# Fold weights in four loads, and VectorE's order in the first group of each sequence

## The edit

The fold's weights come in four loads of two blocks of 128 columns each, where they came in two loads of four blocks, and TensorE waits for each load ahead of its two blocks. In the first group of a sequence other than the first, VectorE divides pair 0's sums ahead of the averages of windows 2 (`window(n, 0, ...)`) and 4 (`window(n, 1, ...)`); before, the first of those stood ahead of the sums. In the first group of each sequence the four gate products stand behind pair 1's sums; before, they stood behind pair 0's.

```diff
-    w_ut = din("w_ut", [128, 2, 4, 512])
+    w_ut = din("w_ut", [128, 4, 4, 256])
...
-            sp.dma_start(out=stg_pw, in_=pool_w).then_inc(d_fold, 16)
-            sp.dma_start(out=stg_ut[:, 0], in_=w_ut[:, 0]).then_inc(d_fold, 16)
-            sp.dma_start(out=stg_ut[:, 1], in_=w_ut[:, 1]).then_inc(d_fold2, 16)
+            sp.dma_start(out=stg_pw, in_=pool_w).then_inc(d_fold[0], 16)
+            for part in range(4):
+                sp.dma_start(out=stg_ut[:, part], in_=w_ut[:, part]).then_inc(d_fold[part], 16)
...
-                pe.wait_ge(d_fold, 32)
                 for kc in range(8):
-                    if kc == 4:
-                        pe.wait_ge(d_fold2, 16)
+                    if kc % 2 == 0:
+                        pe.wait_ge(d_fold[kc // 2], 16 if kc else 32)
                     if kc >= 4:
                         pe.wait_ge(v_fold, kc - 3)
                     for g in range(4):
                         m = pe.matmul(banks[FOLD_BANK[kc % 4]][:, g * 128:(g + 1) * 128],
-                                      lhsT=stg_ut[:, kc // 4, g, kc % 4 * 128:kc % 4 * 128 + 128],
+                                      lhsT=stg_ut[:, kc // 2, g, kc % 2 * 128:kc % 2 * 128 + 128],
                                       rhs=stg_pw[:, g, :], start=True, stop=True)
                     m.then_inc(p_fold, 1)
...
                 if n > 0:
                     n_win = window(n, 2, 1, n_win)
-                    n_win = window(n, 0, 2, n_win)
+                    if tg:
+                        n_win = window(n, 0, 2, n_win)
...
-                    if pair == 0:
-                        if n > 0:
-                            n_win = window(n, 1, 3, n_win)
+                    if pair == 0 and n > 0:
+                        if tg == 0:
+                            n_win = window(n, 0, 2, n_win)
+                        n_win = window(n, 1, 3, n_win)
+                    if pair == (0 if tg else 1):
                         pool_gate(n, 3, 1)
                         pool_gate(n, 2, 2)
                         pool_gate(n, 0, 3)
```

More of the change, by code:

```diff
@@ L226, in build_nc @@
         ones = mats_bf[:, 1, :]
-        stg_ut = Vaug_flat[:, 0:8192].bitcast(F32).rearrange("p (h g d) -> p h g d", h=2, g=4)
+        stg_ut = Vaug_flat[:, 0:8192].bitcast(F32).rearrange("p (h g d) -> p h g d", h=4, g=4)
         stg_uq = xres[:].rearrange("p t c -> p (t c)")[:, 1024:4096].rearrange("p (k c) -> p k c", k=4)
@@ L238, in build_nc @@
         d_wout = sem("d_wout")
-        d_fold, d_fold2, d_wuq, d_wukv = sem("d_fold"), sem("d_fold2"), sem("d_wuq"), sem("d_wukv")
+        d_fold, d_wuq, d_wukv = [sem(f"d_fold{i}") for i in range(4)], sem("d_wuq"), sem("d_wukv")
         d_x = [sem("d_x0"), sem("d_x1")]
@@ L1172, in _laid_out @@
     w_kr = w["w_in"][:, 768:832].reshape(8, 128, 64).transpose(1, 0, 2)
-    w_ut = w["w_in"][:, 1344:1856].reshape(2, 512, 4, 128).transpose(3, 0, 2, 1)
+    w_ut = w["w_in"][:, 1344:1856].reshape(4, 256, 4, 128).transpose(3, 0, 2, 1)
     heads = np.arange(768).reshape(4, 192)
```

## The computation

```python
def pool_branch(u, pool_w, pool_scale):            # windows 2, 4, 8, 16, one for each group of 128 channels
    cs = concatenate([0, cumsum(u, axis=1)])
    means = [(cs[:, hi, g] - cs[:, lo, g]) / (hi - lo) for g, w in enumerate(POOL_WINDOWS)]   # hi = t+1, lo = max(hi-w, 0)
    pooled = stack(means) - u
    return einsum('bsgc,gcd->bsgd', pooled, pool_w) * pool_scale

def reference(x, ...):
    x_q, x_kv, k_rope, gate_a, u_pool, gate_b = split(x @ w_in)
    y_a = mla_branch(x_q, x_kv, k_rope, ...) * silu(gate_a)      # causal softmax attention, 4 heads
    y_b = pool_branch(u_pool, pool_w, pool_scale) * silu(gate_b)
    mix = concatenate([y_a, y_b]) @ w_out
    return layer_norm(alpha * x + mix)
```

## Baseline

| what | value |
|---|---|
| median of three runs | 1263.38 us (1263.1 to 1288.77) |
| the profiled execution's own time | 1263.62 us |
| span of the slowest core in it (core 3) | 1262.6 us |
| spans of all cores | 1260.8 to 1262.6 us |
| TensorE (PE) busy | 1226.6 us, 97% |
| VectorE (DVE) busy | 797.3 us, 63% |
| ScalarE (ACT) busy | 746.5 us, 59% |
| PE's share of the chain that ended last | 85% |
| PE idle until the fold's weights landed | 13.2 us in two waits |

### Profiler output for the unedited kernel

The page is one execution under the profiler, slowest core; times in us unless marked ns, Lnnn a source line. Parts: engine busy times, 40 slices in busy tenths (PEclk is TensorE's granted clock), DMA queues, the critical chain, the costliest instruction groups (busy, mean ns, idle before and its releaser), DMA issues.

```text
span 1262.6 us, 29348 instructions; the slowest of 8 cores (1260.8 to 1262.6 us)
## 1 busy us (share of the span) xinstructions
PE 1226.6 (97%) x10528; PEld 648.4 (51%) x10528; DVE 797.3 (63%) x1349; ACT 746.5 (59%) x1250; POOL 387.4 (31%) x355
## 2 busy tenths in 40 slices
PE   5999999999999999999999999999999999999996
PEld 4454545546544454644644455464554445455463
DVE  3658576393496848458268685827528786664845
ACT  1555666648555564765754655576665556666483
POOL 5233150420516043050161605015024341603202
PEclk9999999999999999999999999999999999999998
DMA  9965233070060606125033330603304242340401
GB/s 202 194 138 132 46 84 93 2 175 4 19 158 18 158 2 142 36 40 137 2 79 98 68 109 19 158 3 84 93 3 117 60 113 64 77 100 2 124 12 68
DMA packets 28076, 102.00 MB, mean 81 GB/s; under 512 B 3232, under 2 KB 3488, under 8 KB 27168
## 3 DMA queue, kind: packets, MB, share of 16 engines
q1 hardware_dynamic: 21744, 77.08, 20.5%
q0 software_dynamic: 5904, 22.74, 12.5%
q10 hardware_dynamic: 288, 0.30, 0.1%
HBM read 89.30 MB, written 33.55 MB: 97 GB/s over the span
## 4 chain that ended last, share of the span: by engine, by line
PE 85%; ACT 8%; DVE 3%; issue 2%; DMA 1%; ACTq 0%; DVEq 0%; SPq 0%
PE ps L444 20%; PE pb L444 17%; PE ps L540 9%; PE ps L523 9%; PE pb L523 9%; ACT pT L810 7%; PE pb L590 5%; PE pb L481 4%; PE ps L481 2%; PE pb L654 2%; DMA Vaug<-w_ut 1%; PE pb L448 1%; PE pb L475 1%; PE ps L475 1%; PE pb L471 1%
## 5 line engine op out<-in xcount | busy, mean ns | idle before, releaser
L810 ACT ACTIVATE pT<-ps 128x1024 bf16<-128x1024 f32 x272 | 275.0, 1024 | 41.9 <-PE ps L540 25.1
L444 PE MATMUL ps<-xT,w_in_bf 128*128 128x512 bf16 x1264 | 287.9, 379 | 0.0
L444 PE MATMUL pb<-xT,w_in_bf 128*128 128x512 bf16 x1040 | 244.3, 381 | 0.9 <-DVE w_in_bf L897 0.9
L444 PEld LDWEIGHTS ps<-xT,w_in_bf 128*128 128x128 bf16 x1264 | 121.8, 98 | 138.8 <-issue 1.0
L381 POOL TENSOR_SCALAR_AFFINE_SELECT pT<-pT 128x256 bf16<-128x256 bf16 x32 | 14.6, 456 | 541.5 <-ACT pT L810 541.5
L540 PE MATMUL ps<-qn,Kn 64*128 64x512 bf16 (+3 forms) x1280 | 165.8, 345 | 4.8 <-ACT pT L810 4.8
L444 PEld LDWEIGHTS pb<-xT,w_in_bf 128*128 128x128 bf16 x1040 | 100.2, 98 | 120.5 <-issue 6.0
L590 PEld LDWEIGHTS pb<-Vaug,pT 64*128 64x128 bf16 x3584 | 124.6, 94 | 40.4 <-issue 4.9
L1075 DVE RECIPROCAL rs<-pb 128x4 f32<-128x4 f32 x64 | 11.5, 179 | 208.4 <-PE pb L590 105.1
L590 PE MATMUL pb<-Vaug,pT 64*128 64x129 bf16 x3584 | 142.2, 217 | 0.0
L523 PE MATMUL pb<-w_out_bf,yT 128*128 128x512 bf16 x512 | 120.4, 379 | 0.0
(11 more groups left out here) (131 smaller groups left out, 1788.4 us busy)
## 6 DMA issues: line engine op xcount, KB each, us to landing
xres<-x SPq DMA_DIRECT2D x64, 512.0 KB, 8.5
out<-xres SPq DMA_DIRECT2D x63, 512.0 KB, 4.3
xT<-x_tr POOLq DMA_DIRECT2D x32, 512.0 KB, 10.9
scrX<-positions SPq DMA_DIRECT2D x15, 256.0 KB, 9.2
w_in_bf<-w_in POOLq DMA_DIRECT2D x5, 512.0 KB, 29.0
Vaug<-w_ut SPq DMA_DIRECT2D x2, 1024.0 KB, 13.2
w_out_bf<-w_out POOLq DMA_DIRECT2D x1, 2048.0 KB, 66.4
xres<-w_uq SPq DMA_DIRECT2D x1, 1536.0 KB, 14.9
```

The source lines that it names most:

```text
L444: m = pe.matmul(banks[bank], lhsT=w_in_bf[:, ORDER[i], kc, :], rhs=xT[:, n % 2, kc, :], start=(kc == 0), stop=(kc == 7))
L810: act.activation(out=pT[:, t % RINGED, :], in_=scores[(t + 1) % 2][:], func=AF.Exp, scale=SCALE).then_inc(a_exp, 1)
```

## Timing with the edit

About level: a run takes 0.34% more time than it did.

The changed kernel takes 1267.8 us (median) against 1263.43 us before: the ratio is 1.0034, 95% interval 1.0023 to 1.0046. It is slower by about 4.4 us, where 4.4 us less were forecast. Runs in which some cores had a much lower clock, one of each kernel here and a few of those further down, are left out of the ratios.

What follows compares the result with a forecast made beforehand. The prediction took TensorE, busy for 97% of the span, to bound the kernel: 1263.4 - 1.9 (fold's weights) - 2.7 (VectorE's order) = 1258.8 us, with 1259.0 us likeliest and a range of 1257.0 to 1263.0 us.

Steps and rivals of the forecast that it cites:

- The last quarter lands when the second half landed: Start, fold's weights: last of four loads lands when the second of two did, 18.62 us, first three quarters multiplied by then.
- Behind the last landing stands half of the second half's 3.81 us of products, 1.9 us less: Start, fold on TensorE: half of the 3.81 us for 32 records remains after the last landing, saving 1.9 us.
- The first projections, behind the fold, only move: Projections after the fold start near 21.5 us, no wait for their weights and tokens; nearly all of 1.9 us lasts.
- VectorE's order gives back the waits for pair 0's divided sums, 2.7 us: First groups of the three later sequences: moving window 2's average behind the sums saves about 0.9 us each, 2.7 us.
- The gate products, moved behind pair 1's sums, cost nothing: First group of a sequence: gates move into time in which VectorE waited for TensorE's transposes, at no cost.
- The way to end slower: Start: smaller loads share DMA engines less well, last quarter 6 us later, fold costs 4.1 us more; 1264.8 us.

Runs made afterwards that it cites:

- two short loads: Changed kernel with the fold's weights in two loads of 4 KB rows, laid out in memory to match: 1265.97 us, ratio 1.0022 against before.

## Review

### Why the prediction missed

The prediction was 1259.0 us with a range of 1257.0 to 1263.0 us; 1267.8 us lies above it. The main cause of the outcome: the fold's weights in four loads land 7 us later than in two, because their rows are half as long and their number is twice as large while another queue shares the DMA engines; and on the slowest core the waits between the four loads let TensorE's clock fall to 1.2 GHz, which costs it 3.8 us, 1.7 us in the last products of the fold and 2.0 us in the first projections, against a core whose clock was back up. With VectorE's new order alone the kernel took 1259.55 us against 1263.09 us before; the four loads on top bring it to 1267.8 us.

- **The last quarter lands when the second half landed, as the bytes and their queue are the same.** This is the step that failed. TensorE could start the last part of the fold at 18.3 us with two loads of 8 KB rows and at 25.4 us with four of 4 KB rows (means over cores). With two loads of 4 KB rows it was 22.2 us, and with four loads of 8 KB rows 21.6 us, so the row length and the number of loads cost 3.9 and 3.3 us each. With GpSimd's queue held until the weights were in, the last of four landed only 0.6 us after the last of two. It is thus the share against the other queue that sets the landing, and the same bytes in the same queue don't fix it.
- **Behind the last landing stands half of the second half's 3.81 us of products, 1.9 us less.** Half of the records did stand there, but on the slowest core they took 3.75 us, since the clock had fallen to 1.2 GHz. On core 1 of the same execution, where it was back at 2.4 GHz by then, they took 2.02 us. The prediction had no term for the clock: it took the 3.81 us from a stretch at 2.4 GHz, with one gap of 1.56 us ahead, and on the slowest core the four loads made three gaps of 1.9 to 2.8 us. With these gaps filled by repeated products, the last 16 records took 2.0 to 2.4 us.
- **The first projections, behind the fold, only move.** The block of 32 took 9.11 us in place of 7.07 us on the slowest core, for the same reason. Core 1 again serves as a comparison:

Timeline of PE on core 1 of the changed kernel, span 1263.5 us:

```profile
25.52 2.02 PE L432 MATMUL ps<-on,Vaug 128*128 128x128 f32 x16 [1.73 <-DMA Vaug<-w_ut]
28.48 7.07 PE L443 MATMUL pb<-xT,w_in_bf 128*128 128x512 bf16 x32 [0.94 <-DVE w_in_bf L896]
```

Its last load landed at the same time as core 5's (25.52 and 25.46 us). Its granted clock had been 0.50 from 17 to 23 us, but was 1.00 again from 24 us on, and it ended 3.6 us earlier than core 5, about the (3.75 - 2.02) + (9.11 - 7.07) = 3.8 us that the two blocks differ by. The metric takes the slowest of eight cores, so it takes the one whose clock was down behind the last landing. The Trainium skill has the rule in "TensorE: Matmul & The Clock Gate", "What's actually happening": the throttled state is the default and activity releases it. Core 5 agrees: it shows 0.50 from 22.7 us on, behind waits of 1.89 and 2.36 us, and 0.97 from 34 to 39 us, when it had worked without a wait since 30.16 us.

From the slowest core with two loads and the new order to the slowest with four, the sum to the second block of projections is +6.71 us (landing 18.75 to 25.46 us), -0.06 us (3.81 to 3.75 us, where the halving and the clock cancel) and +2.04 us (7.07 to 9.11 us): 8.7 us. Their spans differ by 8.6 us, 1258.5 and 1267.1 us.

- **VectorE's order gives back the waits for pair 0's divided sums, 2.7 us.** The mechanism was right and the size a little small. All six waits, 3.2 us, lay in the first groups of the three later sequences; the prediction took 0.9 us each for three groups and left the rest to the very first group, which had none. Alone, the order measured 0.9972 of before (0.9962 to 0.9982), about 3.5 us.
- **The gate products, moved behind pair 1's sums, cost nothing.** They end before the transposes that they could delay: VectorE still waits for TensorE after them (2.16 us in the second sequence's first group), and the new order alone is faster on the whole.
- **The way to end slower** was named: smaller loads that share the DMA engines less well, with the last quarter 6 us later. That was near the 7 us measured. Its time, 1264.8 us, was 3 us low, mostly for want of the clock. What was wrong was to leave it outside the range: in the trace before, the second half's 1 MB landed 7 us behind the first half beside a busy queue, and from 12 to 15 us the two queues' packets went one for one (69 to 66 on core 5), which already said that the weights' share hangs on the length of their rows.

### What to carry to other kernels

A load that is split so that its consumer can start early must be priced by its last part, and beside another busy queue that part moves when the row length or the number of loads changes: keep the rows as long as they were, and read packets by queue over the stretch. If a split also turns one wait of TensorE into several, look at the granted clock on every core, as the metric takes the core on which the clock is down at the worst time. When one change has two independent parts, price and measure them apart: here VectorE's order gained 3.5 us, and the four loads hid it with a loss of 7.9 us.

### What the runs showed of the hardware that was not expected

- While both queues had work, the DMA engines served them one packet for one packet, with rows of 8 KB and of 4 KB alike: from 12 to 15 us 69 packets of weights (0.57 MB) went beside 66 of the other queue (0.23 MB) before, and 98 (0.34 MB) beside 101 (0.36 MB) in the changed kernel.
- Halving the rows cost 3.9 us and doubling the number of loads 3.3 us beside another queue, but both together only 0.6 us without it.
- A single gap of 1.56 us ahead of the second half did not bring the clock down before. With three gaps between four quarters (1.89, 2.36 and 2.80 us on the slowest core) it fell to 1.2 GHz on at least seven cores, not on all at the same time: the slowest was down for the last quarter and the first projections, core 1 was down from 17 to 23 us and up again for the last quarter. With two short loads and one gap, three cores with gaps of 2.9 to 3.2 us kept 3.81 us for the second half, and four with gaps of 3.7 to 4.0 us took 5.44 us, but a core with 2.84 us took 5.17 us.
- TensorE kept busy by repeated float32 products was granted 0.81, neither 0.50 nor 1.00, on two cores of eight from 23 to 37 us, and for some 4 us on two more.
